# Handing out the last in-projection chunk among the first attention heads

**Trace summary.** One profiled execution on the slowest core, in us unless ns is written; L12 is line 12 of the kernel. 1 busy time (PEld: TensorE's weight loads), 2 busy tenths in 40 slices (PEclk: granted clock), 3 DMA queues, 4 the chain that ended last, 5 costly groups with the idle time before them and its releaser, 6 DMA issues.

```text
span 1364.9 us, 18862 instructions
## 1 busy us (share of the span) xinstructions
PE 1341.9 (98%) x6489; PEld 1072.2 (79%) x6489; DVE 1129.6 (83%) x998; ACT 967.1 (71%) x904; POOL 13.7 (1%) x26
## 2 busy tenths in 40 slices
PE   9999999999999999999999999999999999999997
PEld 7877888888787787777777777777777778777775
DVE  6576544444655789999999999999999999999997
ACT  6554533333454478888887888888888887888885
POOL 1100000000000000000000000000000000000000
PEclk9999999999999999999999999999999999999999
DMA  9823555555361049999999999999999999999993
GB/s 373 308 72 118 212 189 185 190 191 194 129 218 60 18 191 413 421 422 422 422 409 355 423 422 422 421 422 367 405 422 422 421 422 387 394 421 421 421 422 149
DMA packets 61401, 433.26 MB, mean 317 GB/s; under 512 B 7066, under 2 KB 7241, under 8 KB 10032
## 3 DMA queue, kind: packets, MB, share of 16 engines
q1 hardware_dynamic: 59312, 426.80, 77.7%
q0 software_dynamic: 1888, 5.78, 1.4%
q10 hardware_dynamic: 160, 0.14, 0.0%
HBM read 431.60 MB, written 1.09 MB: 317 GB/s over the span
## 4 chain that ended last, share of the span: by engine, by line
PE 94%; DVE 3%; ACT 2%; issue 1%; ACTq 0%; DVEq 0%
PE ps L1470 20%; PE ps L1472 20%; PE ps L1471 20%; PE ps L1866 7%; PE ps L1865 6%; PE ps L1880 4%; PE ps L1881 4%; PE ps L1911 2%; PE ps L1477 1%; PE ps L1799 1%; PE ps L1568 1%; PE ps L1595 1%; PE ps L1868 1%; PE ps L1869 1%; DVE wlo L918 1%
## 5 line engine op out<-in xcount | busy, mean ns | idle before, releaser
L918 DVE TENSOR_TENSOR wlo<-raw,whi 128x2048 fp32r<-128x2048 f32 (+1 forms) x403 | 908.6, 2282 | 100.7 <-PE ps L1472 63.3
L548 ACT ACTIVATE whi<-raw 128x2048 fp32r<-128x2048 f32 (+1 forms) x403 | 766.1, 1916 | 122.3 <-PE ps L1472 42.1
L1470 PE MATMUL ps<-whi,xhi 128*128 128x512 f32 (+1 forms) x880 | 347.0, 394 | 5.2 <-DVE wlo L918 2.5
L1472 PE MATMUL ps<-whi,xlo 128*128 128x512 f32 (+1 forms) x880 | 342.1, 389 | 0.0
L1471 PE MATMUL ps<-wlo,xhi 128*128 128x512 f32 (+1 forms) x880 | 342.0, 389 | 0.0
L1470 PEld LDWEIGHTS ps<-whi,xhi 128*128 128x128 f32 x880 | 165.4, 188 | 44.0 <-DVE wlo L918 7.0
L1472 PEld LDWEIGHTS ps<-whi,xlo 128*128 128x128 f32 x880 | 165.2, 188 | 34.4
L1471 PEld LDWEIGHTS ps<-wlo,xhi 128*128 128x128 f32 x880 | 165.5, 188 | 32.6
L1866 PE MATMUL ps<-wlo,xhi 128*64 128x512 f32 x392 | 155.2, 396 | 0.0
L1865 PE MATMUL ps<-whi,xhi 128*128 128x512 f32 x392 | 153.6, 392 | 0.0
L1470 PE MATMUL ps<-whi,thi 128*128 128x512 f32 x320 | 126.8, 396 | 0.1
(11 more groups left out here) (251 smaller groups left out, 1082.1 us busy)
## 6 DMA issues: line engine op xcount, KB each, us to landing
raw<-in_moe_up SPq DMA_DIRECT2D x112, 1024.0 KB, 9.6
raw<-in_moe_gate SPq DMA_DIRECT2D x112, 1024.0 KB, 10.0
raw<-in_moe_down SPq DMA_DIRECT2D x112, 1024.0 KB, 9.7
raw<-in_ffn_up SPq DMA_DIRECT2D x14, 1024.0 KB, 4.8
raw<-in_ffn_gate SPq DMA_DIRECT2D x14, 1024.0 KB, 4.8
raw<-in_ffn_down SPq DMA_DIRECT2D x14, 1024.0 KB, 4.8
raw<-in_dil_w_in SPq DMA_DIRECT2D x10, 1024.0 KB, 4.8
raw<-in_swa_w_in SPq DMA_DIRECT2D x4, 1024.0 KB, 19.1
```

Source lines behind the costliest of these rows:

```text
L548: act.activation(whi[:, c % HIS, 0:span(c)], raw[:, c % RAW, 0:span(c)], ACT.Copy).then_inc(hi_ready, 1)
L918: dve.tensor_tensor(wlo[:, c % LOS, 0:n], raw[:, c % RAW, 0:n], whi[:, c % HIS, 0:n].bitcast(F32), ALU.subtract).then_inc(lo_ready, 1)
L1470: pe.matmul(dst, ahi, bhi, start=start, stop=False)
L1472: return pe.matmul(dst, alo, bhi, start=False, stop=stop)
```

**Starting point.**

| what | before |
|---|---|
| time, median | 1365.34 us |
| the profiled execution: its own time / its span | 1366.74 us / 1364.9 us |
| TensorE busy | 1341.9 us (98%) |
| VectorE busy | 1129.6 us (83%) |
| ScalarE busy | 967.1 us (71%) |
| chain that ended last | PE 94%, DVE 3%, ACT 2%, issue 1% |
| granted TensorE clock, mean | 0.996 |
| HBM, mean over the span | 317 GB/s |

**Reference program.**

```python
def swa_sink_mixer(h, mem_n, table, w_in, sinks, w_mem_kv, w_out):    # layer 0
    p = jnp.einsum('bsd,de->bse', h, w_in)                  # 1024 -> 1408
    q, k, v, qm = jnp.split(p, [768, 960, 1152], axis=-1)   # 12 query heads, 3 key/value heads
    o, _ = banded_attention(q, k, v, bias, SWA_WINDOW - 1, sinks)
    om = memory_attention(qm, mem_n, w_mem_kv)
    return jnp.einsum('bse,ed->bsd', jnp.concatenate([o, om], axis=-1), w_out)

def dilated_mixer(h, mem_n, table, w_in, w_mem_kv, w_out):            # layer 1
    p = jnp.einsum('bsd,de->bse', h, w_in)                  # 1024 -> 2560: 3 groups of (q, k, v), then qm
    # three groups of four heads, weighted by their denominators, and memory_attention as above
```

**Modification.** The last chunk of each layer's in-projection (`FILL`) is no longer done before attention. It is cut into 16 pieces (one row of 128 inputs for one token tile, three matmuls), and TensorE does them in the slots that `PIECES` names. Both token tiles use bank 4, one after the other. Two evictions and two cuts per layer move into the attention loops of ScalarE and VectorE. Layer 0's weight columns are reordered, keys and values first, so that the last chunk holds what the last items need. Score banks become 3, 5, 6, output banks 7, 7, 4, 7. `qk` and `probsT` lie in the buffer of the norm rows (`gain`), whose loads wait for the end of attention. The fillers inside the pipeline are gone.

```diff
+FILL = (C_SO - 1, C_DO - 1)
+NEEDED = (10, 12)
+PIECES = [
+    {0: 3, 1: 3, 2: 2, 4: 2, 5: 2, 6: 2, 7: 2},
+    {0: 3, 1: 2, 2: 2, 3: 1, 5: 2, 6: 2, 7: 2, 8: 2},
+]
+EVICT_0, EVICT_1 = (3, 4), (8, 9)
+CUT_FIRST, CUT_SECOND = (5, 6), (11, 12)
...
-            qk = sb("qk", [P, 2, 512], scope=attending)
-            probsT = sb("probsT", [P, 2, 512], scope=attending)
+        qk, probsT = (gain[:, i, :].rearrange("p (n c) -> p n c", n=2) for i in range(2))
...
-            return 3 + i % 3
+            return (3, 5, 6)[i % 3]
+        FILL_BANK, O_BANKS = 4, (7, 7, 4, 7)
...
 # the loads of the norm rows
+            pool.wait_ge(s_done, ITEMS)
             load_gain(2)
+            load_bias(1)
+            pool.wait_ge(o_done, ITEMS)
             load_gain(3)
-            pool.wait_ge(s_done, ITEMS)
-            load_bias(1)
+            pool.wait_ge(s_done, 2 * ITEMS)
             load_gain(4)
...
 # chunk_out of ScalarE and of VectorE
-                cut_upto(FIRST[c] + CHUNKS[c][2] // 4 + 2)
+                if c not in FILL:
+                    cut_upto(FIRST[c] + CHUNKS[c][2] // 4 + 2)
...
 # attention of ScalarE; VectorE has the same with EVICT_1 and proj[:, 1, ...]
+                    c = FILL[layer]
+                    if n == EVICT_0[layer]:
+                        chunk_out(c, proj[:, 0, CHUNKS[c][3]:CHUNKS[c][3] + CHUNKS[c][1]])
+                    if n == CUT_FIRST[layer]:
+                        cut_upto(FIRST[c] + 3)
+                    if n == CUT_SECOND[layer]:
+                        cut_upto(FIRST[c] + 4)
...
 # TensorE
+            def fill(c, piece):
+                t, i, j = piece // 8, piece // 4 % 2, piece % 4
+                width, u, kt = CHUNKS[c][1], FIRST[c] + i, piece % 8
+                if piece == 0:
+                    pe.wait_ge(ev_act, ACT_EV[c - 2])
+                    pe.wait_ge(ev_dve, DVE_EV[c - 2])
+                elif piece == 8:
+                    pe.wait_ge(ev_act, ACT_EV[c])
+                if t == 0 and j == 0:
+                    pe.wait_ge(lo_ready, u + 1)
+                cols, rows_ = slice(j * width, (j + 1) * width), slice(t * P, (t + 1) * P)
+                last = three(ps[:, FILL_BANK, 0:width], xhi[:, kt, rows_], xlo[:, kt, rows_], whi[:, u % HIS, cols],
+                             wlo[:, u % LOS, cols], kt == 0, kt == KT - 1)
+                if t == 1 and j == 3:
+                    last.then_inc(units_done, 1)
+                elif piece == 7:
+                    last.then_inc(chunk_done, 1)
...
                 for n in range(ITEMS + 4):
+                    if n < 2:
+                        fill_slot(n)
+                    if n == 0:
+                        pe.wait_ge(ev_act, ACT_EV[FILL[layer] - 1])
+                        pe.wait_ge(ev_dve, DVE_EV[FILL[layer] - 1])
+                    if n == NEEDED[layer]:
+                        pe.wait_ge(ev_act, ACT_EV[FILL[layer]])
+                        pe.wait_ge(ev_dve, DVE_EV[FILL[layer]])
...
-                    if n == 0:
-                        keep_warm(1, 2)
...
-                        if i == 0:
-                            keep_warm(1, 3)
+                    if n >= 2:
+                        fill_slot(n)
...
-                        wait(pe, o_out, 3 * layer + max(i // 4 - 1, 0))
+                        wait(pe, o_out, 3 * layer + (0, 1, 1, 2)[i // 4])
...
-            for c in range(C_SI + 1, C_SO):
+            for c in range(C_SI + 1, FILL[0]):
                 chunk(c)
             pe.wait_ge(const_in, 16)
-            keep_warm(1, 2)
-            pe.wait_ge(ev_act, ACT_EV[C_SO - 1])
-            pe.wait_ge(ev_dve, DVE_EV[C_SO - 1])
             attention(0)
...
+    q, kv_, qm = np.split(arrays["swa_w_in"], [768, 1152], axis=2)
+    arrays["swa_w_in"] = np.concatenate([kv_, q, qm], axis=2)
```

More of the change, by code:

```diff
@@ L194, in trunk @@
         hn = sb("hn", [P, TILES, D])
-        with ExitStack() as attending:
-            qk = sb("qk", [P, 2, 512], scope=attending)
         xhi = sb("xhi", [P, KT, SEQ], F32R)
-        with ExitStack() as attending:
-            probsT = sb("probsT", [P, 2, 512], scope=attending)
         xlo = sb("xlo", [P, KT, SEQ], F32R)
@@ L296, in trunk @@
         for i in range(NH):
-            items[0].append((i * HD, 768 + i // 4 * HD, 960 + i // 4 * HD))
+            items[0].append((384 + i * HD, i // 4 * HD, 192 + i // 4 * HD))
             base = i // 4 * 768 + i % 4 * HD
@@ L327, in chunk_bank @@
         def chunk_bank(c, t):
+            if c in FILL:
+                return FILL_BANK
             return 4 + 2 * t + (c - C_DI) % 2 if C_DI <= c < C_DO else 4 + 2 * (c % 2) + t
@@ L393, in keys_twice @@
             dst = free(proj[:, t, K2:K2 + 1], (2 * HD, 3), (HD, 2), (1, HD))
-            col = 768 - CHUNKS[C_SI + 1][3]
-            return dst, free(ps[:, 4 + 2 * ((C_SI + 1) % 2) + t, col:col + 1], (HD, 3), (0, 2), (1, HD))
+            return dst, free(ps[:, chunk_bank(C_SI, t), 0:1], (HD, 3), (0, 2), (1, HD))
         def span(c):
@@ L602, in chunk_out @@
                 k = source_norm(c)
-                cut_upto(FIRST[c] + CHUNKS[c][2] // 4 + 2)
+                if c not in FILL:
+                    cut_upto(FIRST[c] + CHUNKS[c][2] // 4 + 2)
                 act.wait_ge(rstd_done, 2 * k + 1)
                 act.wait_ge(chunk_done, c + 1)
-                if c == C_SI + 1:
+                if c == C_SI:
                     act.activation(*keys_twice(0), ACT.Copy, scale=rstd[:, 2 * k:2 * k + 1])
@@ L743, in _ @@
             preload(ACT.Exp)
-            for c in range(C_DI, C_DO):
+            for c in range(C_DI, FILL[1]):
                 chunk_out(c, proj[:, 0, CHUNKS[c][3]:CHUNKS[c][3] + CHUNKS[c][1]])
@@ L1035, in attention @@
                         dve.tensor_copy(oraw[:, :, 4 * g:4 * g + 4, :].rearrange("p q i d -> p q (i d)"),
-                                        ps[:, 6 + g % 2, :].rearrange("p (q c) -> p q c", q=2)).then_inc(o_out, 1)
+                                        ps[:, O_BANKS[g], :].rearrange("p (q c) -> p q c", q=2)).then_inc(o_out, 1)
                     if n == NH + 1:
                         factors()
+                    c = FILL[layer]
+                    if n == EVICT_1[layer]:
+                        chunk_out(c, proj[:, 1, CHUNKS[c][3]:CHUNKS[c][3] + CHUNKS[c][1]])
+                    if n == CUT_FIRST[layer]:
+                        cut_upto(FIRST[c] + 3)
+                    if n == CUT_SECOND[layer]:
+                        cut_upto(FIRST[c] + 4)
                 weights()
@@ L1046, in memory_out @@
                 dve.tensor_tensor(dst.rearrange("p (i d) -> p i d", i=MH),
-                                  ps[:, 7, t * SEQ:(t + 1) * SEQ].rearrange("p (i d) -> p i d", i=MH),
+                                  ps[:, O_BANKS[3], t * SEQ:(t + 1) * SEQ].rearrange("p (i d) -> p i d", i=MH),
                                   free(sm[:, 108 + 16 * t:109 + 16 * t], (1, MH), (0, HD)), ALU.mult)\
@@ L1143, in _ @@
             xT_lo(T_MIX0, 1)
-            for c in range(C_SI, C_SO):
+            for c in range(C_SI, FILL[0]):
                 chunk_out(c, proj[:, 1, CHUNKS[c][3]:CHUNKS[c][3] + CHUNKS[c][1]])
@@ L1530, in chunk, with fill_slot @@
                         between()
+            def fill(c, piece):
[15 more added lines that the diff above has]
+                    last.then_inc(chunk_done, 1)
             def attention(layer):
                 base = ITEMS * layer
+                def fill_slot(n):
+                    first = sum(v for k, v in PIECES[layer].items() if k < n)
+                    for piece in range(first, first + PIECES[layer].get(n, 0)):
+                        fill(FILL[layer], piece)
                 for n in range(ITEMS + 4):
+                    if n < 2:
[6 more added lines that the diff above has]
+                        pe.wait_ge(ev_dve, DVE_EV[FILL[layer]])
                     if n < ITEMS and n % 2 == 0:
@@ L1594, in attention @@
                                 c0 = qb * SEQ + i % 4 * HD
-                                last = pe.matmul(ps[:, 6 + (base + i) // 4 % 2, c0:c0 + HD],
+                                last = pe.matmul(ps[:, O_BANKS[i // 4], c0:c0 + HD],
                                                  probsT[:, i % 2, j * P:(j + 1) * P], kv(layer, i, m, v),
@@ L1701, in mixed_transposed @@
                 transpose_x(op, t)
-            keep_warm(4, 3)
+            keep_warm(5, 3)
             mixed_transposed(0, T_CAT0, 0)
@@ L1745, in _ @@
             chunk(C_DI, T_MIX1, lambda: norm_transposed(3, T_MIX1, 1))
-            for c in range(C_DI + 1, C_DO):
+            for c in range(C_DI + 1, FILL[1]):
                 chunk(c)
-            keep_warm(1, 2)
-            pe.wait_ge(ev_act, ACT_EV[C_DO - 1])
-            pe.wait_ge(ev_dve, DVE_EV[C_DO - 1])
             attention(1)
```

**After the run.** The edit cost 0.67% of the run time.

| | before | after |
|---|---|---|
| time, median | 1364.07 us | 1373.13 us |
| ratio after / before, 95% interval | | 1.0067 [1.0055, 1.0080] |
| the profiled execution: own time / span | 1366.74 / 1364.9 us | 1376.74 / 1374.8 us |
| out-projection of layer 0 begins (span) | 106.51 us | 116.86 us |
| expert stage begins (span) | 493.35 us | 506.18 us |

The kernel is 9.1 us slower, clear of noise and well within 2%. The lag arises in the two attentions. It is read best at the start of the expert stage, because that stage took between 866.7 and 871.6 us in the six profiled executions of this study, and because the profiled executions lie above their medians, that of before by 2.7 us and that of after, the slowest of its five, by 3.6 us. The median before is now that of five executions, one of which stands far off the others (2709.86 us).

What follows compares the result with a forecast made beforehand. The prediction took TensorE to bound the kernel where the change acts, with room only at the head. Its terms, -8.0 + 1.0 + 7.5 + 1.0, gave about +1.5 us, perhaps one more for the clock: 1367.5 us, likely 1361 to 1373.

Steps and rivals of the forecast that it cites:

- the second cut: In each layer's softmax chain, with no piece left to cover it: TensorE loses 3.5 to 4 us per layer.
- The first cut: In the attention loops, pieces cover most of VectorE's standstill: about 1 us left in layer 0, none in layer 1.
- a clock disturbed by the new pauses: In the attentions, the clock may add one more microsecond to the sum of about +1.5 us.
- the gain: At each attention's head, pieces replace fillers: roughly 3.5 and 4.5 us saved; the other half of the chunk saves nothing.
- evictions of the chunk and the shared output bank: In the attentions, evictions and the output bank shared by two head groups cost another 0.5 us a layer.
- The other side named in the prediction: If the softmax chain's lead absorbs both cuts, the 8 us saved remain: about 1358 us; no chance of its own given.

**Why the prediction was wrong.**

It summed the change to 1.5 us more, with perhaps one more microsecond for the clock (1367.5 us, 1361 to 1373). The kernel took 1373.13 us, 9.1 us more than before and just past the range. The direction and the place were right; two sizes were not.

- **Main cause.** The second weight cut of each layer stands in the softmax chain as one block: ScalarE 1.9 us, and VectorE waits for it and then cuts for 2.3 us. TensorE waits 7.0 us for this in the two layers, and the clock that falls with these waits slows the work behind them. With the same cut spread as four quarters, ScalarE's some slots ahead of VectorE's, and the rest of the change kept, the kernel took 1362.45 us, 10.7 us less than the change as made. This is shown.
- **Right: the waits.** The prediction priced the second cut at 3.5 to 4 us per layer. TensorE waited 1.75 + 1.46 = 3.2 us in layer 0 and 3.8 us in layer 1. The first cut, put at 1 us in layer 0 and nothing in layer 1 because the pieces cover it, left waits of 0.24 us for `probsT` and 0.26 us for the shared output bank, both in layer 0.
- **Wrong, the term that failed most: the clock.** The prediction let "a clock disturbed by the new pauses" add one more microsecond. The granted clock fell to 0.50 for about 20 us in layer 0 and some 7 us in layer 1. The work behind the waits took 8.2 us longer than before in layer 0 (22.28 against 14.08 us) and 2.3 us longer in layer 1 (11.30 against 8.99 us to the end of the attention). Filling the waits with idle matmuls (fillers), which starts no other work earlier, kept the clock at 1.00 and took 3.9 us off the median (1369.21 us); between the two profiled executions, of which the changed kernel's is the slowest of its five, the expert stage began 9.7 us earlier by it. A pause of VectorE put alone into the kernel before, with nothing handed out, made TensorE wait 3.83 us and cost 7.9 us.
- **Wrong, smaller: the gain.** The prediction took 3.5 and 4.5 us from the head, though its own terms (4.0 less 0.8, 5.3 less 1.2) make 3.2 and 4.1 us; the traces give 3.1 and 3.5 us. For evictions of the chunk and the shared output bank it took 1.0 us; the wait for the single PSUM bank alone was 1.50 us in layer 0 and 0.61 us in layer 1. So about 4 us are left to set against the 7 us of waits.

In the profiled executions the terms close: -3.9 us (the pieces, net, up to the second cut: 0.9 in layer 0, 3.0 in layer 1), +7.0 us (its waits) and +8.2 and +2.3 us (the clock), less the 0.6 us that a slow spell of the kernel before cost that kernel, make 13.0 us; the expert stage begins 12.8 us later. The medians lie 9.1 us apart; there -3.9 and +7.0 us leave 6.0 us to the clock, and the fillers gave back 3.9 us. The 2 us between are not settled: executions of the changed kernel differ in how long the clock stays low (mean 0.989 at 1376.74 us, 0.994 at 1371.46 us).

The other side named in the prediction, all 8 us saved, did not come even without the cut: with the second cut reduced to 8 columns, so that most of one weight unit per layer is left out, the kernel took 1358.31 us, and its expert stage began 3.8 us earlier than before the change.

**What to carry to other kernels.**

Work moved into a pipeline of three engines is priced not by its busy time but by the longest time it keeps one engine from the chain; where two engines do it one after the other in one slot, that time is the sum of both (here 1.79 us of standing and 2.29 us of cutting for VectorE). Cut it into short pieces (0.7 us each here), and let the first engine's pieces run slots ahead of the second's; here both were done at once. And price a new pause of TensorE twice: once for the wait, once for the work behind it, which may run at half clock. Here 3.2 us of waits were followed by 8.2 us lost to the clock.

**What the runs showed of the hardware.**

The stretch at half clock did not follow the length of the pause. After two waits of 1.75 and 1.46 us, with 1.6 us of work between, it lasted about 20 us, with TensorE busy in all 16.00 us of the part from 98 to 114 us; after one wait of 3.80 us (layer 1) or 3.83 us (the pause put into the kernel before) it was over within some 7 us. What ends it is not shown here; the long one was over at about 115 us, while TensorE was transposing the out-projection's input and 2 us before its 512-column matmuls began.

Nor was every pause followed by a fall. In the changed kernel a wait of 1.50 us at the head of layer 0's attention left the clock at 1.00. Behind layer 1's attention TensorE waits 1.54 us, before and after the change: in the kernel before, the clock was at 0.50 behind that wait for about 3.4 us, in the changed kernel it stayed at 1.00. What decides is not shown.

The Trainium skill, "TensorE: Matmul & The Clock Gate", section "Part 1: The HAM clock gate", names two states of this clock, 1.2 and 2.4 GHz. The trace agrees: the stretch that lies wholly in the slow spell shows 0.50, and values such as 0.55 or 0.89 belong to stretches in which it changes.
